# Level matrices of a blocked triangular inverse: X turned by VectorE, or X and its transpose both updated by TensorE products

## The chip, the cores and the metric

One Trainium2 chip (trn2), of which one core is used. The metric is the device time of one execution in microseconds, taken as the median of three runs. TensorE multiplies matrices, VectorE (DVE) and ScalarE (ACT) do elementwise work, GpSimd (POOL) helps with it, and SyncE (SP) issues the weight loads.

## The reference

The program computes two blocks of a network on 256 tokens of width 1024: six token mixers, each with a feed-forward part. The change lies in one mixer, the gated delta net, and there in its chunked form. Of that, this is what matters:

```python
# chunks of 64 tokens, 16 heads of width 128
a_strict = jnp.where(strict, jnp.einsum('bnhid,bnhjd->bnhij', k_beta, kc) * decay, 0.0)
lhs = a_strict + jnp.eye(GDN_CHUNK, dtype=f32)
u = lax.linalg.triangular_solve(lhs, vc * bch[..., None], left_side=True, lower=True, unit_diagonal=True)
w = lax.linalg.triangular_solve(lhs, k_beta * jnp.exp(gc)[..., None], left_side=True, lower=True, unit_diagonal=True)
...
def step(S, xs):
    u_n, w_n, qk_n, q_n, k_n, d_n = xs
    v_new = u_n - jnp.einsum('bhck,bhkv->bhcv', w_n, S)
    o_n = jnp.einsum('bhck,bhkv->bhcv', q_n, S) + jnp.einsum('bhij,bhjv->bhiv', qk_n, v_new)
    S = S * d_n[..., None, None] + jnp.einsum('bhck,bhcv->bhkv', k_n, v_new)
    return S, o_n
```

For each head and each chunk the inverse of the 64 x 64 unit triangular matrix `lhs` is wanted, in order to get `u` and `w` by products.

## The kernel before

All engines run one long program, each with its own instruction stream, ordered by semaphores. The weights come as 512 KB items of eight 128 x 128 tiles. ScalarE rounds each item to a high part (L102), GpSimd or VectorE subtracts to get a low part (L141, L124), and a product of a weight tile with an activation tile is three matmuls (L164, L165, L166).

The gated delta net (`gdn_heads`, L2638) walks over four groups of four heads (`hg`, 0 to 3), and in each over two halves of 128 tokens (`a`, 0 and 1), each with two chunks. Its TensorE stream is written by hand: between the steps of a group it calls `some(fill, n)`, which issues n weight tiles (3n matmuls) of the projections that the next group needs. So the big projections fill the time in which the other engines work on the small matrices. `some(fill, KT)` is 8 tiles or 24 matmuls, one item. What the fill of item m leaves in PSUM is read by VectorE in `taken(m)`: five operations of the convolution (`mixed`, L3221 to L3230) or one of the gate (`gate`, L3237). Two banks take turns, so the fill of an item waits until the item two before it has been read (`g.read`).

The inverse is built by doubling. `X` holds the inverse of the diagonal blocks of the level before, for four heads and four 32-row blocks at once, `XT` its transpose, and `MT[l - 1]` the transposed part of the matrix that joins blocks at level l. Levels 2 to 5 each do this, for a = 0 and a = 1:

- TensorE: M times X into PSUM bank a (L2958; 16 matmuls of 32 x 32 for each a, on the four tiles on the diagonal of the array).
- ScalarE: copies that to `Ps` (L3157).
- TensorE: X times Ps into the same bank (L2976; again 16 for each a). It reads XT as an operand, and so waits for both `g.pc` (Ps copied) and `g.xt` (XT made).
- VectorE: `X` minus that (L3357), for both a, and then the transposes of `X` to `XT` (L3370), for both a.

Level 1 needs no product: VectorE forms XT = I - MT[0] (L3353) and transposes it to X (L3365). At level 5 the transposes are written as eight pieces straight into the diagonal blocks of `inv` (L3374). Level 6 joins 32 to 64 with half as many matmuls (L2962, L2981). After the matmuls of each level comes one `some(fill, KT)` (at level 2 of groups 1 to 3 the sums of squares of the group before are put between its tiles, L2839), and one stands ahead of level 2, after the transposes of v and k (L2940, L2943). VectorE does `taken(F + l)` after each level, and `taken(F)` ahead of level 1; `F` is the first item of the group. Levels 1 and 2 on GpSimd and ScalarE bring other work: GpSimd makes MT of levels 2 to 5 (L3447) and scales keys (L3458), ScalarE scales values and keys (L3141, L3164), takes SiLU and squares of the group before (L3081, L3084) and, in the last group, makes high parts of finished heads (L3094).

Of the kernel before, what the change touches and what calls it, by code (L numbers as in the profile page):

```python
# [26 lines left out]
P = 128  # L27
# [2586 lines left out]
GB = 32  # L2614
# [14 lines left out]
def some(fill, n):  # L2629
    for _ in range(n):  # L2630
        next(fill, None)
# [6 lines left out]
def gdn_heads(k, ctx, v):  # L2638
# [86 lines left out]
    g.xt = k.sem("gdn_x_turned")  # L2725
# [82 lines left out]
    def _(pe):  # L2808
# [102 lines left out]
        for hg in range(NG):  # L2911
# [35 lines left out]
            some(fill, KT)  # L2947
            for l in levels[1:]:
                for a in range(2):
                    if l < LEVELS:  # L2950
                        pe.wait_ge(g.mt, 4 * hg + 2 + a + 1)
                    pe.wait_ge(g.x, 12 * hg + 2 * (l - 2) + a + 1)
                    for hh in range(HG):
                        at = slice(hh * GB, (hh + 1) * GB)
                        if l < LEVELS:
                            for r in range(P // GB):
                                b = block_of(r)
                                mm = pe.matmul(k.ps[b, a, at], MT[b, l - 1, a, hh, :], X[b, a, hh, :],  # L2958
# [6 lines left out]
                for a in range(2):  # L2965
                    pe.wait_ge(g.pc, 10 * hg + 2 * (l - 2) + a + 1)
                    pe.wait_ge(g.xt, 10 * hg + 2 * (l - 2) + a + 1)
                    if l == LEVELS:
                        pe.wait_ge(g.vc, U + a + 1)
                        pe.wait_ge(g.kc, U + a + 1)  # L2970
                    for hh in range(HG):
                        at = slice(hh * GB, (hh + 1) * GB)
                        if l < LEVELS:
                            for r in range(P // GB):
                                b = block_of(r)
                                mm = pe.matmul(k.ps[b, a, at], XT[b, a, hh, :], Ps[b, a, hh, :], start=True, stop=True,  # L2976
                                               tile_position=(GB * r, GB * r))
                        else:
                            for r in range(0, P // GB, 2):
                                b = block_of(r + 1)  # L2980
                                mm = pe.matmul(k.ps[block_of(r), 2 + a, at], Ps[b, a, hh, :], inv[b, a, hh, b], start=True, stop=True,  # L2981
                                               tile_position=(GB * (r + 1), GB * r))
                    mm.then_inc(g.px, 1)
# [71 lines left out]
    def _(act):  # L3055
# [62 lines left out]
        for hg in range(NG):  # L3118
# [33 lines left out]
            for l in levels[1:]:  # L3152
                for a in range(2):
                    act.wait_ge(g.p, 10 * hg + 2 * (l - 2) + a + 1)
# [43 lines left out]
    def _(dve):  # L3198
# [121 lines left out]
        for hg in range(NG):  # L3320
# [28 lines left out]
            for l in levels:  # L3349
                for a in range(2):  # L3350
                    if l == 1:
# [10 lines left out]
                for a in range(2):  # L3362
# [4 lines left out]
                    if l < LEVELS:  # L3367
                        dve.wait_ge(g.x, 12 * hg + 2 * (l - 1) + a + 1)
# [553 lines left out]
```

## Time and profile before

| | |
|---|---|
| median of 3 runs | 2479.29 us (2476.48 to 2482.38) |
| the profiled execution | 2482.38 us, span of the trace 2480.6 us |
| PE (TensorE matmul) busy | 2309.6 us, 93% of the span |
| DVE, ACT, POOL busy | 63%, 48%, 31% |
| share of the chain that ended last | PE 69%, DVE 8%, ACT 4%, issue 2% |
| mean granted TensorE clock | 0.962 of full speed |

The profile is one execution recorded by the hardware. It is read with the median beside it: the profiled execution was the slowest of the three. PE is the matmul side of TensorE and PEld its weight loads. Matmul ends are modelled, so a busy PE is not PE at its peak, and starts are the better measure. A matmul in float32 has two records of each kind. The row after "idle before" names the engine and line that ended the wait; "issue" means a wait for nothing that the profile shows.

### The profile page before, as it was taken

The page shows a single profiled execution, that of the slowest core. Times are in us where ns is not written, and L with a number is a line of the kernel's source. Part 1 is how long each engine was busy: PE and PEld are TensorE (multiplying, and loading weights), DVE is VectorE, ACT ScalarE, POOL GpSimd, SP SyncE. Part 2 cuts the span into 40 slices and gives each one's busy share as a digit, 9 for nine tenths or more (in the row PEclk, how much of TensorE's full clock was granted, in tenths as well). Part 3 has the DMA queues.
Part 4 walks back from the last instruction along what each step waited for, and adds up shares of the span by engine and source line. Part 5 has one row for each costly group of instructions (what it writes and reads, how often), then busy time and mean ns, then how long its engine had stood idle before and what let it go on. Part 6 is the DMA issues. An engine that isn't in the chain of part 4 may idle for free.

```text
span 2480.6 us, 52063 instructions
## 1 busy us (share of the span) xinstructions
PE 2309.6 (93%) x20530; PEld 2218.5 (89%) x20530; DVE 1563.7 (63%) x2768; ACT 1186.7 (48%) x1956; POOL 780.3 (31%) x682
## 2 busy tenths in 40 slices
PE   7899787999999998899999999899997899999998
PEld 6899776999978988899999999789997898988997
DVE  3779787566631776666566666847667665536665
ACT  4544654544444665544444356544444445534333
POOL 1211588100068554300000037750003565554000
PEclk9999888999999999999999999999998999988999
DMA  4575200455536453455345554335552222223552
GB/s 172 202 200 179 95 1 1 136 195 183 173 125 193 142 140 114 137 186 177 128 162 183 181 164 147 123 99 188 184 186 75 74 78 88 76 86 118 181 192 85
DMA packets 103604, 344.30 MB, mean 139 GB/s; under 512 B 16400, under 2 KB 22064, under 8 KB 102912
## 3 DMA queue, kind: packets, MB, share of 16 engines
q1 hardware_dynamic: 102560, 339.61, 42.2%
q0 software_dynamic: 864, 2.16, 0.4%
q8 instruction: 129, 2.11, 0.4%
q14 instruction: 51, 0.42, 0.1%
HBM read 340.56 MB, written 1.16 MB: 138 GB/s over the span
## 4 chain that ended last, share of the span: by engine, by line
PE 69%; DVE 8%; ACT 4%; issue 2%; SPq 0%; POOL 0%; DMA 0%; DVEq 0%; ACTq 0%; POOLq 0%
PE ps L164 20%; PE ps L165 19%; PE ps L166 19%; ACT hi L102 1%; PE ps L289 1%; PE ps L1571 1%; DVE dr_aq L3338 1%; PE ps L3025 1%; DVE h_low L328 1%; PE ps L2976 1%; PE ps L1581 1%; DVE reciprocal_root L356 0%; PE ps L3018 0%; DVE lo L124 0%; PE ps L1594 0%
## 5 line engine op out<-in xcount | busy, mean ns | idle before, releaser
L164 PE MATMUL ps<-h_high,hi 128*128 128x256 f32 x3384 | 994.5, 294 | 47.1 <-DVE h_low L328 28.5
L165 PE MATMUL ps<-h_low,hi 128*128 128x256 f32 x3384 | 970.6, 287 | 0.0
L166 PE MATMUL ps<-h_high,lo 128*128 128x256 f32 x3384 | 970.2, 287 | 0.0
L102 ACT ACTIVATE hi<-raw 128x1024 fp32r<-128x1024 f32 x623 | 647.8, 1052 | 372.7 <-PE ps L166 371.8
L164 PEld LDWEIGHTS ps<-h_high,hi 128*128 128x128 f32 x3384 | 662.4, 196 | 65.6 <-DVE h_low L328 33.5
L165 PEld LDWEIGHTS ps<-h_low,hi 128*128 128x128 f32 x3384 | 663.2, 196 | 0.7
L166 PEld LDWEIGHTS ps<-h_high,lo 128*128 128x128 f32 x3384 | 662.3, 196 | 0.0
L124 DVE TENSOR_TENSOR lo<-raw,hi 128x1024 fp32r<-128x1024 f32 x422 | 509.7, 1224 | 214.4 <-ACT hi L102 213.9
L141 POOL TENSOR_TENSOR lo<-raw,hi 128x512 fp32r<-128x512 f32 x384 | 495.5, 1316 | 284.0 <-ACT hi L102 283.4
L164 PE MATMUL ps<-hidden_high,hi 128*128 128x256 f32 x1088 | 307.0, 282 | 5.0 <-DVE lo L124 3.3
L165 PE MATMUL ps<-hidden_low,hi 128*128 128x256 f32 x1088 | 308.6, 284 | 0.0
L166 PE MATMUL ps<-hidden_high,lo 128*128 128x256 f32 x1088 | 308.1, 283 | 0.0
L515 ACT ACTIVATE h<-h 128x256 f32<-128x256 f32 x132 | 55.1, 418 | 382.4 <-DVE h L532 382.4
L124 POOL TENSOR_TENSOR lo<-raw,hi 128x1024 fp32r<-128x1024 f32 x9 | 21.5, 2400 | 628.5 <-ACT hi L102 623.7
L164 PEld LDWEIGHTS ps<-hidden_high,hi 128*128 128x128 f32 x1088 | 207.7, 191 | 6.5 <-issue 4.4
L165 PEld LDWEIGHTS ps<-hidden_low,hi 128*128 128x128 f32 x1088 | 205.1, 189 | 0.0
L166 PEld LDWEIGHTS ps<-hidden_high,lo 128*128 128x128 f32 x1088 | 205.1, 188 | 0.0
L313 POOL TENSOR_TENSOR h<-h 128x256 f32<-128x256 f32 x36 | 27.6, 766 | 338.2 <-ACT h L278 335.4
L532 DVE TENSOR_TENSOR h<-ps,reciprocal_root 128x256 f32<-128x256 f32 x132 | 56.0, 424 | 111.7 <-PE ps L166 107.3
L1283 POOL TENSOR_TENSOR s_parts<-s_g,s_cw 128x512 f32<-128x512 f32 x64 | 80.7, 1283 | 19.8 <-DVE s_g L1266 11.9
L538 DVE TENSOR_TENSOR hidden_high<-h 128x256 fp32r<-128x256 f32 x132 | 57.0, 432 | 30.6 <-ACT h L515 30.6
L1167 PE MATMUL ps<-s_parts,s_cT 128*32 128x128 f32 x256 | 41.0, 313 | 31.2 <-POOL s_parts L1289 31.2
(470 smaller groups left out, 3278.2 us busy)
## 6 DMA issues: line engine op xcount, KB each, us to landing
raw<-in_weights SPq DMA_DIRECT2D x623, 512.0 KB, 3.5
at_bias<-bias_group SPq DMA_DIRECT2D x64, 64.0 KB, 2.8
consts<-in_consts SPq DMA_DIRECT2D x1, 1506.5 KB, 8.4
x<-in_x SPq DMA_DIRECT2D x1, 1024.0 KB, 4.8
s_cT<-in_s_b SPq DMA_DIRECT2D x1, 1024.0 KB, 7.5
s_cw<-in_s_c SPq DMA_DIRECT2D x1, 1024.0 KB, 9.5
s_parts<-in_s_bn SPq DMA_DIRECT2D x4, 256.0 KB, 9.3
s_cT<-s_rows POOLq DMA_DIRECT2D x16, 64.0 KB, 9.6
```

Source lines behind the costliest of these rows:

```text
L102: act.activation(k.hi[:, item % CUT, :], k.raw[:, item % RAW, :], ACT.Copy).then_inc(k.item_rounded, 1)
L124: engine.tensor_tensor(k.lo[:, item % CUT, :], k.raw[:, item % RAW, :], k.hi[:, item % CUT, :].bitcast(F32), ALU.subtract)\
L141: ins = pool.tensor_tensor(k.lo[:, item % CUT, at], k.raw[:, item % RAW, at], k.hi[:, item % CUT, at].bitcast(F32), ALU.subtract)
L164: pe.matmul(out, wh, xh, start=start, stop=False, **more)
L165: pe.matmul(out, wh, xl, start=False, stop=False, **more)
L166: return pe.matmul(out, wl, xh, start=False, stop=stop, **more)
L313: pool.tensor_tensor(k.h[:, 0, :], k.h[:, 0, :], k.h[:, j, :], ALU.add).then_inc(k.sq_added.s, 1)
L515: act.activation(silu[:, b % 2, :], gate[:, b % 2, :], ACT.Silu).then_inc(k.silu_done.s, 1)
L532: dve.tensor_tensor(gate[:, b % 2, :], k.ps[:, gates[b % 2], 0:T], k.rs[:, 0, :], ALU.mult).then_inc(k.gate_done.s, 1)
L538: dve.tensor_tensor(hid_h[:, b % 2, :], silu[:, b % 2, :], up[:, b % 2, :], ALU.mult)
L1167: pe.matmul(k.ps[32 * j:32 * j + 32, 2 + kt % 2, near:near + C], t.cT[:, 0, v, cidx(kt, j, d), :, :].rearrange("p a b -> p (a b)"), H[:, q ...
L1283: ins = pool.tensor_tensor(prod[:, a, :, :], spread(g[:, s, a:a + 1, :], 1, 2), tab[:, q % 3, :, :], ALU.mult)
```

## The change

At every level TensorE now makes both X and its transpose, and VectorE no longer transposes.

- Level 1 gets a TensorE step of its own: MT[0] times the identity (32 matmuls for both a), which gives M in PSUM; VectorE forms X = I - M and XT = I - MT[0] from the two. The `some(fill, KT)` that stood ahead of the loop now comes after this step.
- At levels 2 to 5 the product X times Ps is followed by its mirror, Ps times XT, into PSUM bank 2 + a: 16 more matmuls for each a. VectorE subtracts each from X and from XT. At level 5 the second subtraction writes the diagonal blocks of `inv` in eight pieces.
- The semaphore `g.xt` is gone. `g.x` now counts both matrices, for one a after the other. The waits for `g.vc` and `g.kc` (values and keys read from banks 2 and 3) move from level 6 to level 2. The counts of `g.p` grow by two a group.

```diff
--- before.py
+++ after.py
@@ -2722,7 +2722,6 @@
     g.pc = k.sem("gdn_m_x_copied")
     g.px = k.sem("gdn_x_m_x")
     g.x = k.sem("gdn_x_updated")
-    g.xt = k.sem("gdn_x_turned")
     g.u = k.sem("gdn_u_in_psum")
     g.w = k.sem("gdn_w_in_psum")
     g.uc = k.sem("gdn_u_copied")
@@ -2944,43 +2943,47 @@
                 mm.then_inc(g.kt, 1)
                 if a == 0 and hg:
                     some(fill, KT)
-            some(fill, KT)
-            for l in levels[1:]:
+            for l in levels:
                 for a in range(2):
                     if l < LEVELS:
-                        pe.wait_ge(g.mt, 4 * hg + 2 + a + 1)
-                    pe.wait_ge(g.x, 12 * hg + 2 * (l - 2) + a + 1)
+                        pe.wait_ge(g.mt, 4 * hg + (2 if l > 1 else 0) + a + 1)
+                    if l > 1:
+                        pe.wait_ge(g.x, 12 * hg + 2 * (l - 2) + a + 1)
                     for hh in range(HG):
                         at = slice(hh * GB, (hh + 1) * GB)
                         if l < LEVELS:
                             for r in range(P // GB):
                                 b = block_of(r)
-                                mm = pe.matmul(k.ps[b, a, at], MT[b, l - 1, a, hh, :], X[b, a, hh, :],
+                                mm = pe.matmul(k.ps[b, a, at], MT[b, l - 1, a, hh, :], ident[b, b] if l == 1 else X[b, a, hh, :],
                                                start=True, stop=True, tile_position=(GB * r, GB * r))
                         else:
                             for r in range(0, P // GB, 2):
                                 mm = pe.matmul(k.ps[block_of(r + 1), a, at], AQ[block_of(r), a, hh, 0, GB:2 * GB], X[block_of(r), a, hh, :],
                                                start=True, stop=True, tile_position=(GB * r, GB * (r + 1)))
                     mm.then_inc(g.p, 1)
-                for a in range(2):
-                    pe.wait_ge(g.pc, 10 * hg + 2 * (l - 2) + a + 1)
-                    pe.wait_ge(g.xt, 10 * hg + 2 * (l - 2) + a + 1)
-                    if l == LEVELS:
-                        pe.wait_ge(g.vc, U + a + 1)
-                        pe.wait_ge(g.kc, U + a + 1)
-                    for hh in range(HG):
-                        at = slice(hh * GB, (hh + 1) * GB)
-                        if l < LEVELS:
-                            for r in range(P // GB):
-                                b = block_of(r)
-                                mm = pe.matmul(k.ps[b, a, at], XT[b, a, hh, :], Ps[b, a, hh, :], start=True, stop=True,
-                                               tile_position=(GB * r, GB * r))
-                        else:
-                            for r in range(0, P // GB, 2):
-                                b = block_of(r + 1)
-                                mm = pe.matmul(k.ps[block_of(r), 2 + a, at], Ps[b, a, hh, :], inv[b, a, hh, b], start=True, stop=True,
-                                               tile_position=(GB * (r + 1), GB * r))
-                    mm.then_inc(g.px, 1)
+                if l > 1:
+                    for a in range(2):
+                        pe.wait_ge(g.pc, 10 * hg + 2 * (l - 2) + a + 1)
+                        if l == 2:
+                            pe.wait_ge(g.vc, U + 1)
+                            pe.wait_ge(g.kc, U + 1)
+                        for hh in range(HG):
+                            at = slice(hh * GB, (hh + 1) * GB)
+                            if l < LEVELS:
+                                for r in range(P // GB):
+                                    b = block_of(r)
+                                    pe.matmul(k.ps[b, a, at], XT[b, a, hh, :], Ps[b, a, hh, :], start=True, stop=True,
+                                              tile_position=(GB * r, GB * r))
+                                for r in range(P // GB):
+                                    b = block_of(r)
+                                    mm = pe.matmul(k.ps[b, 2 + a, at], Ps[b, a, hh, :], XT[b, a, hh, :], start=True, stop=True,
+                                                   tile_position=(GB * r, GB * r))
+                            else:
+                                for r in range(0, P // GB, 2):
+                                    b = block_of(r + 1)
+                                    mm = pe.matmul(k.ps[block_of(r), 2 + a, at], Ps[b, a, hh, :], inv[b, a, hh, b], start=True, stop=True,
+                                                   tile_position=(GB * (r + 1), GB * r))
+                        mm.then_inc(g.px, 1)
                 if hg and l == 2:
                     pe.wait_ge(g.vc, U + 2)
                     pe.wait_ge(g.kc, U + 2)
@@ -3151,7 +3154,7 @@
             rounded(F, F + 1)
             for l in levels[1:]:
                 for a in range(2):
-                    act.wait_ge(g.p, 10 * hg + 2 * (l - 2) + a + 1)
+                    act.wait_ge(g.p, 12 * hg + 2 * (l - 1) + a + 1)
                     if l > 2 or hg:
                         act.wait_ge(g.px, 10 * hg + 2 * (l - 3) + a + 1)
                     act.activation(Ps[:, a, :, :], packed(a), ACT.Copy).then_inc(g.pc, 1)
@@ -3349,30 +3352,25 @@
             for l in levels:
                 for a in range(2):
                     if l == 1:
+                        dve.wait_ge(g.p, 12 * hg + a + 1)
                         dve.wait_ge(g.mt, 4 * hg + a + 1)
-                        dve.tensor_tensor(XT[:, a, :, :], idb, MT[:, 0, a, :, :], ALU.subtract).then_inc(g.xt, 1)
+                        dve.tensor_tensor(X[:, a, :, :], idb, packed(a), ALU.subtract)
+                        dve.tensor_tensor(XT[:, a, :, :], idb, MT[:, 0, a, :, :], ALU.subtract).then_inc(g.x, 1)
                         continue
                     dve.wait_ge(g.px, 10 * hg + 2 * (l - 2) + a + 1)
                     if l < LEVELS:
-                        dve.tensor_tensor(X[:, a, :, :], X[:, a, :, :], packed(a), ALU.subtract).then_inc(g.x, 1)
+                        dve.tensor_tensor(X[:, a, :, :], X[:, a, :, :], packed(a), ALU.subtract)
+                    if l < LEVELS - 1:
+                        dve.tensor_tensor(XT[:, a, :, :], XT[:, a, :, :], packed(2 + a), ALU.subtract).then_inc(g.x, 1)
+                    elif l == LEVELS - 1:
+                        for r in range(P // GB):
+                            b = block_of(r)
+                            ins = dve.tensor_tensor(inv[b, a, :, b], XT[b, a, :, :], packed(2 + a)[b, :, :], ALU.subtract)
+                        ins.then_inc(g.x, 1)
                     else:
                         for r in range(0, P // GB, 2):
                             ins = dve.tensor_scalar(inv[block_of(r), a, :, block_of(r + 1)], packed(2 + a)[block_of(r), :, :], -1.0, None, ALU.mult)
                         ins.then_inc(g.x, 1)
-                for a in range(2):
-                    if l == 1:
-                        dve.wait_ge(g.xt, 10 * hg + a + 1)
-                        dve.transpose(X[:, a, :, :], XT[:, a, :, :]).then_inc(g.x, 1)
-                        continue
-                    if l < LEVELS:
-                        dve.wait_ge(g.x, 12 * hg + 2 * (l - 1) + a + 1)
-                    if l < LEVELS - 1:
-                        dve.transpose(XT[:, a, :, :], X[:, a, :, :]).then_inc(g.xt, 1)
-                    elif l == LEVELS - 1:
-                        for r in range(P // GB):
-                            b = block_of(r)
-                            ins = dve.transpose(inv[b, a, :, b], X[b, a, :, :])
-                        ins.then_inc(g.xt, 1)
                 if hg and l == 3:
                     head_variance(hg - 1)
                 if hg and l == 5:
```

## Rows read from the trace of the kernel before

**Rows 1.** Busy time by stretch: levels 2 to 6 of the four groups, sum line

```profile
sum 131.72, PE 123.45 PEld 116.62 DVE 78.63 ACT 61.80 POOL 84.89; mean PE 30.86 PEld 29.15 DVE 19.66 ACT 15.45 POOL 21.22
```

**Rows 2.** Timeline, level 2 of group 0 (start, duration, engine)

```profile
1943.29 0.64 PEld L2958 LDWEIGHTS ps<-dr_x,dr_mt 32*32 32x32 f32 x64 [0.16 <-issue]
...
1944.15 0.64 PEld L2976 LDWEIGHTS ps<-dr_ps,dr_xt 32*32 32x32 f32 x64 [0.22 <-ACT dr_ps L3157]
...
1944.68 0.58 DVE L3357 TENSOR_TENSOR dr_x<-dr_x,ps 128x128 f32<-128x128 f32 x2 [3.51 <-PE ps L2976]
1944.84 0.19 PEld L164 LDWEIGHTS ps<-h_high,hi 128*128 128x128 f32 x1
...
1947.60 0.48 DVE L3230 SCALAR_TENSOR_TENSOR gdn_qk<-conv_in,vec,ps 128x256 f32<-128x256 f32 x1
...
1947.89 0.64 PEld L2958 LDWEIGHTS ps<-dr_x,dr_mt 32*32 32x32 f32 x64
```

**Rows 3.** Groups by line, VectorE, 1925 to 2215 us

```profile
L3338 DVE TENSOR_TENSOR dr_aq<-dr_e,ps 32x128 f32<-32x128 f32 x48 | 13.5, 281 | 0.5
...
L3357 DVE TENSOR_TENSOR dr_x<-dr_x,ps 128x128 f32<-128x128 f32 x32 | 9.2, 288 | 38.4 <-PE ps L2976 37.9
...
L3370 DVE STREAM_TRANSPOSE dr_xt<-dr_x 128x128 f32<-128x128 f32 x24 | 6.0, 287 | 0.0
```

**Rows 4.** Timeline, ahead of level 2 of group 1

```profile
2007.81 0.29 DVE L3347 TENSOR_TENSOR dr_mt<-dr_aq,consts 128x128 f32<-128x128 f32 x1
2007.95 0.25 PEld L2943 LDWEIGHTS ps<-consts,gdn_qk 128*128 128x128 f32 x2
...
2010.04 0.48 DVE L3230 SCALAR_TENSOR_TENSOR gdn_qk<-conv_in,vec,ps 128x256 f32<-128x256 f32 x1
...
2010.58 0.39 PE L164 MATMUL ps<-h_high,hi 128*128 128x256 f32 x1 [2.14 <-DVE gdn_qk L3230]
```

**Rows 5.** Timeline, level 5 of group 2

```profile
2109.48 0.25 PE L2976 MATMUL ps<-dr_ps,dr_xt 32*32 32x32 f32 x5 [1.18 <-issue]
```

**Rows 6.** Timeline, group 3, ahead of level 2 to the fill after level 3

```profile
2161.88 0.39 PE L164 MATMUL ps<-h_high,hi 128*128 128x256 f32 x1
...
2168.14 0.81 PEld L2976 LDWEIGHTS ps<-dr_ps,dr_xt 32*32 32x32 f32 x64 [2.56 <-ACT dr_ps L3157]
...
2178.90 0.94 PEld L2976 LDWEIGHTS ps<-dr_ps,dr_xt 32*32 32x32 f32 x64
...
2181.24 0.28 PEld L164 LDWEIGHTS ps<-hidden_high,hi 128*128 128x128 f32 x1 [1.41 <-DVE gdn_z L3237]
```

**Rows 7.** Busy time by stretch: length, PE to POOL, then granted clock, DMA

```profile
1937.94:1943.10 5.16, 5.16 (x24) 5.16 (x24) 3.09 (x9) 0.00 (x0) 5.16 (x8) 0.50 0.00 0
2010.58:2014.90 4.32, 4.32 (x23) 4.32 (x24) 3.10 (x9) 3.34 (x4) 2.94 (x5) 0.60 0.00 0
2085.98:2090.40 4.42, 4.42 (x24) 4.42 (x24) 3.10 (x9) 3.35 (x4) 3.04 (x5) 0.61 0.00 0
2109.67:2114.00 4.33, 4.33 (x27) 4.33 (x24) 4.00 (x13) 0.00 (x0) 1.67 (x2) 0.61 0.32 110
2168.14:2185.97 17.83, 16.55 (x256) 16.03 (x256) 6.28 (x16) 6.12 (x17) 11.68 (x12) 0.52 0.23 71
2232.46:2240.90 8.44, 8.44 (x46) 8.44 (x46) 0.43 (x3) 3.46 (x4) 4.06 (x4) 0.60 0.25 74
```

**Rows 8.** Groups by line, 1925 to 2215 us: busy, mean ns, idle before

```profile
L2976 PE MATMUL ps<-dr_ps,dr_xt 32*32 32x32 f32 x1024 | 13.2, 198 | 5.3 <-ACT dr_ps L3157 2.5 <-issue 1.4
L2958 PE MATMUL ps<-dr_x,dr_mt 32*32 32x32 f32 x1024 | 12.6, 197 | 0.3 <-issue 0.3
...
L2976 PEld LDWEIGHTS ps<-dr_ps,dr_xt 32*32 32x32 f32 x1024 | 11.2, 110 | 7.3 <-ACT dr_ps L3157 5.6 <-issue 1.6
L2958 PEld LDWEIGHTS ps<-dr_x,dr_mt 32*32 32x32 f32 x1024 | 10.7, 108 | 2.6 <-issue 0.8
```

**Rows 9.** Waits of PE in total, 1925 to 2215 us (us, times, longest)

```profile
PE ps L164 <- DVE gdn_qk L3230: 8.6, 3, 4.3
```

## The prediction, made before the changed kernel was run

> **What bounds the kernel now.** I read the page first: TensorE is busy for 93% of the span and holds 69% of the chain that ended last. That is an average, so I then asked for the busy time of the stretches that hold levels 2 to 6 of the four groups. There TensorE is busy for 123.45 of 131.72 us and VectorE for 78.63 [rows 1]: the reader is to see that TensorE sets the pace in just the stage that the change touches. The timeline of one level shows how. From the start of one M times X to the next is 1947.89 - 1943.29 = 4.60 us: 0.64 us of weight loads for 64 records (32 float32 matmuls), a wait of 0.22 us for ScalarE's copy, 0.64 us for X times Ps, then the fill, whose first load starts at 1944.84 and which runs up to the next level [rows 2]. VectorE is not late anywhere in it: its last operation of the convolution ends at 1947.60 + 0.48 = 1948.08, before the next product for it to subtract is there, and over all levels it waits 37.9 us for those products [rows 3]. So what is taken off VectorE buys nothing here by itself, and what is put on TensorE is paid.
>
> The next views are those of the exceptions: the waits of TensorE ahead of level 2 [rows 4], a wait with "issue" as its cause in group 2 [rows 5], the last group [rows 6], and the granted clock [rows 7].
>
> **Levels 2 to 5, TensorE.** Each gets one more batch of 32 small matmuls, for 4 levels and 4 groups: 16 batches. One batch is the same 64 records as X times Ps, on the same four tiles of the array. The price of one more is its pitch, since a batch behind a batch hides the end of the first: 64 load records in 0.64 us, 10 ns each [rows 2]. In group 3 levels 2 and 3 ran at a lower granted clock, and the batch took 0.81 and 0.94 us there [rows 6]. The sum is 14 x 0.64 + 0.81 + 0.94 = 10.7 us. From below it is 16 x 0.64 = 10.2 us; from above, the mean PE busy time of a batch with its tail, 13.2 / 16 = 0.82 us [rows 8], or 13.2 us. I take 10.7, because the new batch stands directly behind its twin without a wait between. Nothing can hide it: the one wait near by, 0.22 us for the copy, stands ahead of the first half (a = 0), and the new half comes after it.
>
> The rows have four tiles working side by side: 64 records in 0.64 us, while one record's load takes 110 ns by the mean [rows 8]. The Trainium skill, in "TensorEngine Tiling (Array Packing)", section Instruction Overhead, says that every matmul has an overhead of about 60 cycles and that tiling a dimension that is already small gains nothing. Taken one by one, its 60 cycles at 2.4 GHz would be, as an estimate, 25 ns a record, 1.6 us a batch and 25.6 us for the 16. The trace does not agree for these four tiles, at 10 ns a record, and the sum goes by the trace.
>
> **Level 1, TensorE.** Four more batches of 0.64 us. In group 1 the transposes of k are issued by 2007.95 + 0.25 = 2008.20, MT[0] of a = 1 is there at 2007.81 + 0.29 = 2008.10, and the fill waits for `taken(F)` until 2010.58, an idle time of 2.14 us [rows 4]. The batch ends near 2009.0 and is hidden by that wait. The waits of the same kind add up to 8.6 us over groups 0, 1 and 2 [rows 9], and I take them all to cover it. In group 3 the fill starts at 2161.88 with no wait, so the batch pushes it back by 0.64 us; but X times Ps of level 2 then waits 2.56 us for ScalarE, which is late with the squares and high parts of the group before and isn't moved by this batch [rows 6]. So it is hidden there too: 0 us. With the covers gone it would be 4 x 0.64 = 2.6 us.
>
> **VectorE.** Two subtractions of 288 ns at a pitch of 0.29 us take the place of two transposes at a pitch of 0.25 (6.0 / 24), and at level 5 eight subtractions of 32 partitions (281 ns, L3338) that of eight pieces of transpose [rows 3]. The difference is under 0.1 us a level. X of a = 0 is due 0.32 us later, since its semaphore now comes after 32 matmuls and not 16; `taken` then starts later by about 0.5 us, and the fill by 0.64. The next level waits for XT as well as X, and at level 5 for all of the pieces: 0.64 + 0.2 + 0.29 + 4 x 0.29 + 0.29 + 4 x 0.29 = 3.7 us after the start of X times Ps, against 1.28 us of matmuls and a fill of 1947.89 - 1944.84 = 3.05 us. This is covered with 0.6 us to spare: 0 us. If it were short in all four groups, it would cost some tenths in each.
>
> **One place where VectorE's chain is on the path.** After level 3 of group 3 the fill waits 1.41 us for the gate (L3237) [rows 6], which VectorE does after X and both transposes. After the change what follows the last product is X and XT of a = 1, 0.58 us, in place of X of a = 1 and both transposes, 0.29 + 0.50: -0.2 us.
>
> **The moved waits.** The wait for `g.vc` and `g.kc` at level 2 holds up the X times Ps of that level and all that is queued behind it on TensorE. ScalarE copies v and k right behind TensorE's transposes, which are issued by 2008.20 in group 1, and level 2 comes only after the fill that starts at 2010.58 [rows 4]: 0 us. No DMA is added and none moved.
>
> **Instruction supply.** Two waits of X times Ps, 1.4 us together, and one of M times X, 0.3 us, have "issue" as their cause [rows 8]; the longest, 1.18 us, falls in the middle of a batch [rows 5]. The small matmuls are the densest stretch of instructions. There are 2304 such matmul records now (1024 + 1024, and at level 6, with half as many for a group, 256), and 1280 are added: 1.7 / 2304 x 1280 = +0.9 us. The bounds are -1.5 us (none is left) and what the third rival gives.
>
> **The sum.** 10.7 + 0 + 0 - 0.2 + 0 + 0.9 = +11.4 us. Against the profiled execution, 2482.4 us, this is 2493.8. That execution is 3.1 us over the median of 2479.3, so for a median I expect 2479.3 + 11.4 = 2490.7 us.
>
> **The rivals.** A difference of 0.2%, 5.0 us, is about what a measurement of this kernel can tell from no change.
>
> *The clock falls inside the levels.* In the loop TensorE now goes 0.64 + 0.22 + 0.64, with the gaps at both ends some 1.75 us, between two fills; this becomes 2.4 us. In group 1 an idle time of 2.14 us was followed by a stretch at a granted clock near 0.5, that is 1.2 GHz, for most of 4.32 us, and in group 2 the same; in group 2 level 5, a 1.18 us gap within the small batches was followed by another [rows 4, 5, 7]. If the small matmuls hold the clock up hardly more than idleness does, 2.4 us is enough. Against it speaks that no level without such a gap lost the clock. A fill of 24 matmuls took 5.16 us at 0.50 [rows 7] and takes 3.05 at full clock: 2.1 us each. Four to eight levels hit give +8 to +17 us, 2499 to 2508 us. The Trainium skill, in "TensorE: Matmul & The Clock Gate", section HAM oscillation, describes a kernel of short matmul bursts between waits whose clock falls again in every round; whether small matmuls keep the clock up like large ones, no row here shows.
>
> *Instruction supply gives out.* The burst without a fill grows from 256 to 384 instruction records (loads and matmuls). If stalls like the 1.18 us one come in four more levels, each with a slow stretch behind it (4.33 us at 0.61 [rows 7] is 0.78 of it at half clock, so 1.7 us lost), this is 4 x 2.9 = +12 more: 2502 us.
>
> *The clock stays up (the other sign).* Of a stretch with the mean granted clock c, (1 - c) / 0.5 is at half clock. The six slow stretches [rows 7] so hold 5.2 + 3.5 + 3.4 + 3.4 + 17.1 + 6.8 = 39 us of it; half of it, 19.7 us, is lost by them, less about 1 us of idleness. The level 1 batch breaks up the idle time that precedes the first three, and shifts the rest. If the 17.8 us stretch of group 3 shrinks to 4 us, that gives back 6 to 7 us and the result is near +5, 2484 us, on the edge of no change. If all six went, it would be 11.4 - 18.7 = -7, 2472 us and faster. It decides from 16.4 us given back. For it speaks that the drops follow short gaps; against it, that a gap of 1.5 us remains in groups 1 and 2 and about as much in group 0.
>
> *The change doesn't do what it says.* If VectorE's transposes were what TensorE waited for, taking them away would pay. The rows speak against it: TensorE's only waits inside the levels are for ScalarE's copy and for "issue" [rows 8].
>
> **How the numbers follow.** The plain sum, 2486 to 2496 us: 0.61. The clock inside the levels: 0.15. Instruction supply: 0.08. Part of the slow stretches saved, near 2480 to 2484 us: 0.10. All of them saved, faster: 0.04. A wait on VectorE after all, so that the gain pays for the work, no change: 0.02. The range of 2483 to 2505 us holds the first case, most of the second and third and the edge of the fourth, about 0.82. Faster 0.04, within 0.2% 0.12, slower 0.84.
>
> **What the changed profile would show.** A new group of 1024 records on the line of Ps times XT with 10 to 11 us of load time; one level of group 0 in 5.24 us and not 4.60; a level 1 batch of 256 records in all, starting before the first fill, whose start keeps its place behind L3230; VectorE still waiting for the products. I would be wrong if the level stayed near 4.6 us, if the records of the two batches overlapped so that a pair took less than 1.28 us, if next-level products waited for VectorE, or if the granted clock in the levels differed from before.

## The result: 1.6% slower, and the profile after

The changed kernel takes 2515.62 us (median of 4 runs, 2511.0 to 2520.26) against 2477.89 us (4 runs, 2473.28 to 2482.38): a ratio of 1.0156 with a 95% interval of 1.0136 to 1.0178. That is 37.7 us more; +11.4 us were forecast, and 2515.62 lies outside the range of 2483 to 2505 us. The direction was right, and the size was missed by a factor of three.

The profiled execution of after took 2515.1 us with a span of 2513.3 (before: 2482.4 and 2480.6). The page of after, summary and chain:

```profile
span 2513.3 us, 54591 instructions
...
PE 2324.7 (92%) x21810; PEld 2234.8 (89%) x21810; DVE 1557.7 (62%) x2768; ACT 1187.2 (47%) x1956; POOL 784.3 (31%) x682
...
PE 69%; DVE 7%; ACT 4%; issue 2%; POOL 0%; DMA 0%; SPq 0%; DVEq 0%; ACTq 0%; POOLq 0%
```

TensorE's share fell by a point while it had 1280 matmuls more to do, so new work alone does not make up the 32.7 us of span. The chain names "issue" for 2% in both kernels: two digits of a share don't show what follows. Groups by line of after, 1925 to 2250 us (busy, mean ns, idle before), against [rows 3, 8]:

```profile
L2979 PE MATMUL ps<-dr_xt,dr_ps 32*32 32x32 f32 x1024 | 23.6, 201 | 14.7 <-issue 14.7
L2975 PE MATMUL ps<-dr_ps,dr_xt 32*32 32x32 f32 x1024 | 23.4, 203 | 7.1 <-issue 3.9 <-ACT dr_ps L3160 1.9
...
L3362 DVE TENSOR_TENSOR dr_x<-dr_x,ps 128x128 f32<-128x128 f32 x32 | 9.2, 287 | 70.7 <-PE ps L2979 70.2
...
L2957 PE MATMUL ps<-consts,dr_mt 32*32 32x32 f32 x256 | 3.6, 205 | 1.4 <-DVE dr_mt L3350 1.4
```

L2975 and L2979 alternate four and four, so each group's busy time covers the other's, and the two must not be added. What is new is the idle time before them. The waits of TensorE in the same stretch (us, times, longest), where [rows 8] had 1.4 and 0.3 us of issue and [rows 9] 8.6 us:

```profile
PE ps L2979 <- issue: 14.7, 8, 2.8
PE ps L164 <- DVE gdn_qk L3233: 4.7, 3, 1.8
PE ps L2975 <- issue: 3.9, 3, 1.9
...
PE ps L166 <- issue: 1.1, 2, 0.8
```

Waits for issue are 14.7 + 3.9 + 1.1 = 19.7 us, 13 times, in place of 1.7. The wait views name nothing that releases them. Where they fall is seen in the timeline, level 2 of group 0:

```profile
1942.61 0.26 PE L2975 MATMUL ps<-dr_ps,dr_xt 32*32 32x32 f32 x8
...
1946.25 0.27 PE L2979 MATMUL ps<-dr_xt,dr_ps 32*32 32x32 f32 x3 [2.47 <-issue]
...
1946.71 0.58 PE L164 MATMUL ps<-h_high,hi 128*128 128x256 f32 x1
```

The stall comes near the end of the pair of batches, in the middle of a block of four, and the fill behind it starts at half speed: 0.58 us for its first matmul, where the same one of the kernel before took 0.38 us:

```profile
1944.84 0.38 PE L164 MATMUL ps<-h_high,hi 128*128 128x256 f32 x1
```

The next level of the same group has no stall until its fill is running, and then one of 0.50 us in the weight loads:

```profile
1952.06 0.64 PEld L2957 LDWEIGHTS ps<-dr_x,dr_mt 32*32 32x32 f32 x64 [0.15 <-issue]
1952.92 0.15 PEld L2975 LDWEIGHTS ps<-dr_ps,dr_xt 32*32 32x32 f32 x8 [0.22 <-ACT dr_ps L3160]
...
1954.16 0.19 PEld L164 LDWEIGHTS ps<-h_high,hi 128*128 128x128 f32 x1
...
1956.75 0.19 PEld L166 LDWEIGHTS ps<-h_high,lo 128*128 128x128 f32 x1 [0.50 <-issue]
...
1957.78 0.64 PEld L2957 LDWEIGHTS ps<-dr_x,dr_mt 32*32 32x32 f32 x64
```

From the first load of X times Ps to that of the fill is 1954.16 - 1952.92 = 1.24 us (forecast 1.28), and the level takes 5.72 us, 5.22 without the 0.50 us (forecast 5.24).

The granted clock of after (length, PE busy, clock, DMA share, GB/s), slow stretches, the level just shown with its 0.50 us stall (1952.06), levels 1 to 5 of group 1 (2018.00), and last the stage from its first transpose to the last matmul of level 6 in group 3:

```profile
1945.00:1952.00 7.00, 5.75 (x45) 0.51 0.22 77
1952.06:1957.78 5.72, 5.31 (x218) 1.00 0.02 3
1968.90:1972.40 3.50, 3.50 (x19) 0.51 0.43 154
2018.00:2050.00 32.00, 24.43 (x952) 1.00 0.21 69
2050.00:2054.30 4.30, 4.30 (x26) 0.60 0.38 126
2112.60:2122.40 9.80, 9.67 (x219) 0.50 0.17 61
2136.40:2143.00 6.60, 6.28 (x81) 0.50 0.24 82
2197.80:2218.10 20.30, 18.22 (x319) 0.50 0.25 80
1928.30:2233.10 304.80, 272.29 (x5262) 0.90 0.22 73
```

The same stage of before:

```profile
1929.90:2198.80 268.90, 250.18 (x3984) 0.93 0.25 82
```

So the stage grew by 304.8 - 268.9 = 35.9 us, and the rest of the span is 3.2 us shorter. The parts, from rows: the 16 mirror batches, 10.7 us as forecast (their measured pitch is the forecast one or slightly less); waits for issue, 19.7 - 1.7 = 18.0; and the lower clock. By (1 - c) / 0.5 the time at half clock goes from 0.07 / 0.5 x 268.9 = 37.6 us to 0.10 / 0.5 x 304.8 = 61.0. TensorE is busy for 93% of the slow stretches shown here and for 96% of those of [rows 7] that lie in the stage; half of what is so busy was lost, (61.0 x 0.93 - 37.6 x 0.96) / 2 = 10.3 us. The clock has two digits, so this is an estimate, good to 2 or 3 us. Level 1 adds nothing: the wait for the convolution is 8.6 - 4.7 = 3.9 us shorter, and in its place stand four batches of 0.64 us and a new wait of 1.4 us for MT (L2957). The parts make 39.0 us against 35.9 measured, a difference about as large as what the clock leaves open.

The view of DMAs tells what the stalls wait for. It has two queues for instructions, q8 and q14; from one kernel to the other only q8 has more packets. In the 2.47 us of the stall above (1943.78 to 1946.25) it shows

```profile
q8 instruction: 1, 0.02, 2.4%
```

which is one packet; its share of the time of 16 DMA engines is 2.4%, so it took 0.024 x 16 x 2.47 = 0.95 us. Shorter windows put its start at 1944.0, so TensorE goes on about 1.3 us after its end. Each of the 13 stalls of this stage ends that way, 1.2 to 1.5 us after the end of a q8 packet and 2.2 to 2.8 us after its start, and so do the three of the kernel before. What comes in such a packet can be counted. The page has 139 of them in place of 129, for 1280 more loads and 1280 more matmuls: 256 instructions each. And between a stall of after and the next in the same group lie 127, 254 or 381 matmuls, and as many loads to within one, so always one, two or three times 127 (1956.76 to 1960.14: 127; 1946.25 to 1956.75: 254; 2123.67 to 2136.71: 381). TensorE's instructions come in blocks of about 256, and a stall is the end of a block whose successor is not there yet. At 10 ns for a load and its matmul a block lasts 1.3 us within the small matmuls, less than the 2.2 to 2.8 us that the next needs.

### The profile page after: what moved, and what is told of

Same layout as the page of the kernel before. It is cut to its first block, busy times and chain, and to the rows that moved or that the text cites. A ratio compares the mean times of both kernels' runs of the same rounds, so it can differ in the third digit from the quotient of the medians.

```text
span 2513.3 us, 54591 instructions
## 1 busy us (share of the span) xinstructions
PE 2324.7 (92%) x21810; PEld 2234.8 (89%) x21810; DVE 1557.7 (62%) x2768; ACT 1187.2 (47%) x1956; POOL 784.3 (31%) x682
## 4 chain that ended last, share of the span: by engine, by line
PE 69%; DVE 7%; ACT 4%; issue 2%; POOL 0%; DMA 0%; SPq 0%; DVEq 0%; ACTq 0%; POOLq 0%
PE ps L164 20%; PE ps L165 19%; PE ps L166 19%; ACT hi L102 1%; PE ps L289 1%; PE ps L1571 1%; DVE dr_aq L3341 1%; PE ps L2975 1%; PE ps L3028 1%; DVE h_low L328 1%; PE ps L1581 0%; PE ps L3021 0%; PE ps L2979 0%; PE ps L1594 0%; DVE lo L124 0%
## 5 line engine op out<-in xcount | busy, mean ns | idle before, releaser
L166 PE MATMUL ps<-h_high,lo 128*128 128x256 f32 x3384 | 971.9, 287 | 1.1 <-issue 1.1
L166 PEld LDWEIGHTS ps<-h_high,lo 128*128 128x128 f32 x3384 | 663.9, 196 | 1.5 <-issue 1.5
L166 PE MATMUL ps<-hidden_high,lo 128*128 128x256 f32 x1088 | 308.4, 283 | 0.0
L124 POOL TENSOR_TENSOR lo<-raw,hi 128x1024 fp32r<-128x1024 f32 x9 | 21.4, 2397 | 629.2 <-ACT hi L102 624.4
L166 PEld LDWEIGHTS ps<-hidden_high,lo 128*128 128x128 f32 x1088 | 205.4, 189 | 0.0
```

Of the source, the lines that this page charges most:

```text
L124: engine.tensor_tensor(k.lo[:, item % CUT, :], k.raw[:, item % RAW, :], k.hi[:, item % CUT, :].bitcast(F32), ALU.subtract)\
L166: return pe.matmul(out, wl, xh, start=False, stop=stop, **more)
```

## The experiments

Each ratio is to the kernel before, run on the same chip in the same rounds, with its 95% interval. Differences in us are between medians and can lie 2 us beside what the ratio gives. "Issue waits" are TensorE's waits for issue in this stage, from the view of waits. The question was what a stall depends on: work of TensorE, number of instructions in one burst, VectorE's new program, or the weight DMAs beside it. The kernels with added matmuls (3, 4, 11 and 13) also carry the change's move of two waits to level 2.

### 1 and 2. Level 1 alone, and the mirrors alone

e1_level1_only: before, with the identity product at level 1 and none of the rest.

```diff
+            for a in range(2):
+                pe.wait_ge(g.mt, 4 * hg + a + 1)
+                ... pe.matmul(k.ps[b, a, at], MT[b, 0, a, hh, :], ident[b, b], ...)
+                mm.then_inc(g.p, 1)
             some(fill, KT)
...
-                        dve.transpose(X[:, a, :, :], XT[:, a, :, :])
+                        dve.tensor_tensor(X[:, a, :, :], idb, packed(a), ALU.subtract)
```

> Only the level 1 product is added to the kernel before; levels 2 to 5 keep their transposes. Supply theory (the cost is TensorE waiting for instructions in the dense stretches of small matmuls, with slow clock behind it): level 1 is 256 records in a stretch that is idle anyway and is followed by a fill, so the time is within 3 us of before. Rival (the added TensorE step at level 1 with its wait for MT[0] is what costs, by moving the first fill or the clock): +10 us or more.

Measured: 2473.37 us against 2476.6, ratio 0.9991 (0.9979 to 1.0003): no change. The wait for the convolution's readout fell from 8.6 to 4.7 us, so the batch is hidden in it.

e2_mirrors_only: after, with level 1 as before.

```diff
-            for l in levels:
+            some(fill, KT)
+            for l in levels[1:]:
...
-                        dve.tensor_tensor(X[:, a, :, :], idb, packed(a), ALU.subtract)
+                        dve.transpose(X[:, a, :, :], XT[:, a, :, :])
```

> The mirrors of levels 2 to 5 alone; level 1 as before. Supply theory: nearly the whole loss, +30 to +37 us, with 10 or more waits for issue within the batches. Rival (level 1): less than half of it.

Measured: 2509.68 us, ratio 1.0139 (1.0122 to 1.0156), +33.1 us. Issue waits 7.0 + 6.5 + 1.9 = 15.4 us. Nearly all of the 37.7 us is in the mirrors of levels 2 to 5.

### 3 and 4. TensorE time without the records, and records without VectorE

e3_time_dose: before, with three float32 128x128 matmuls of the identity behind each X times Ps of levels 2 to 5, meant to have the TensorE time of a mirror batch, in 3 matmuls instead of 32.

```diff
+                    if l < LEVELS:
+                        for i in range(2 - a):
+                            mm = pe.matmul(k.ps[:, 2 + a, i * P:(i + 1) * P], ident, ident, start=True, stop=True)
                     mm.then_inc(g.px, 1)
```

> The kernel before, with three 128 x 128 float32 matmuls of the identity in place of each mirror batch: about the same TensorE time (6 records at 0.11 us = 0.66 us a level, 10.6 us in all) but 12 instruction records and not 128; their result is not used. Supply theory: +10 to +13 us and no new waits for issue. Rival (TensorE time and the longer stretch without a fill lose the clock by themselves): +25 us or more.

Measured: 2487.61 us, ratio 1.0037 (1.0018 to 1.0057), +11.0 us. A group, the starts of two levels, and the stage of this kernel:

```profile
L2976 PE MATMUL ps<-dr_ps,dr_xt 32*32 32x32 f32 x1024 | 15.3, 199 | 3.8 <-ACT dr_ps L3160 2.5
...
1947.94 0.64 PEld L2958 LDWEIGHTS ps<-dr_x,dr_mt 32*32 32x32 f32 x64
...
1953.50 0.64 PEld L2958 LDWEIGHTS ps<-dr_x,dr_mt 32*32 32x32 f32 x64
...
1928.90:2212.40 283.50, 265.68 (x4078) 0.93 0.24 78
```

A level takes 1953.50 - 1947.94 = 5.56 us, 0.96 more than in [rows 2], so the three matmuls are not the equal of a mirror batch but half as long again: 15.4 us for the 16, and the stage grew by 14.6. That the median rose by only 11.0, the number of the plain sum, is luck; the runs of this kernel lie 14 us apart. The point stands all the more: with more TensorE time but few instructions TensorE has no wait for issue, and the clock stays at before's 0.93. Longer time away from the fill costs no clock if it is spent in large matmuls; what small ones do to it this run can't tell.

e4_record_dose: before, with the mirror matmuls issued and their result left unused; VectorE's program is that of before.

```diff
                                 mm = pe.matmul(k.ps[b, a, at], XT[b, a, hh, :], Ps[b, a, hh, :], ...)
+                            for r in range(P // GB):
+                                b = block_of(r)
+                                mm = pe.matmul(k.ps[b, 2 + a, at], Ps[b, a, hh, :], XT[b, a, hh, :], ...)
```

> The kernel before with the 16 mirror batches added and not used: VectorE works as before, with its transposes. Supply theory: the same loss as the mirrors, +28 to +37 us, since VectorE has no part in it. Rival (the loss comes from VectorE's new order, X then XT for one a after the other, or from its PSUM reads): about +11 us, the bare TensorE time.

Measured: 2509.45 us, ratio 1.0142 (1.0122 to 1.0162), +32.9 us. Its waits and its stage:

```profile
PE ps L2976 <- issue: 11.7, 6, 3.4
...
PE ps L2980 <- issue: 4.7, 3, 1.8
...
PE ps L165 <- issue: 0.2, 1, 0.2
...
1924.60:2228.20 303.60, 269.85 (x5008) 0.90 0.23 73
```

The records alone give the whole loss of e2, with 16.6 us of issue waits and the clock of after. VectorE has no part in it that can be measured. Runs 3 and 4 together are the core of the case: e4 adds less TensorE time than e3, and is 22 us slower.

### 5 and 6. The fill in two halves

Half of each fill is put between M times X and X times Ps, so that no burst of small matmuls is longer than the pair (in 13 of the 16 levels; level 2 of groups 1 to 3 stays as it was). Here e5_split_fill on after; e6_split_fill_before is the same on before, for the price of splitting itself.

```diff
                     mm.then_inc(g.p, 1)
+                if l > 2 or l == 2 and not hg:
+                    some(fill, KT // 2)
...
-                    some(fill, KT)
+                    some(fill, KT // 2)
```

> The changed kernel with the fill of each level cut in two: half of it (12 matmuls) between M X and X Ps, half behind the mirrors. Same instructions, but the stretch of small matmuls is cut from 384 instruction records to 128 and 256 in 13 of 16 levels. Burst theory (the supply runs out because a stretch is too dense for too long): waits for issue fall from 19.7 us to under 6, and the time to before +10 to +18 us. Rival (only the number of instructions counts): the waits stay above 14 us and the time stays at +30 us or more.

> The same cut of the fill in the kernel before, without mirrors: bursts of 256 records become two of 128, and the wait of 0.22 us for the copy of Ps is covered. Burst theory: the 1.7 us of waits for issue go, with the slow stretch behind one of them, and 0.2 us a level: 3 to 7 us faster. Rival: within 2 us of before, or slower by a wait of the next level for VectorE.

Measured: e5 2504.65 us, ratio 1.0112 (1.0094 to 1.013); e6 2487.42 us, ratio 1.0042 (1.0026 to 1.0058). The split itself cost 9 us where I had expected a gain of 3 to 7: ScalarE's copy of Ps is late for 4.6 us and not 2.5, and a new wait of 4.4 us for the norms' variance appears. Against that base the change costs 2504.65 - 2487.42 = 17.2 us, not 37.7. Issue waits of e5:

```profile
PE ps L2981 <- issue: 4.5, 4, 1.7
...
PE ps L2977 <- issue: 2.9, 2, 2.1
...
PE ps L2957 <- issue: 2.5, 4, 0.9
```

With 0.2 us at L166 that is 10.1 us, half of after's 19.7. Under 6 us were expected, and a time 10 to 18 us over before; it is 26.2 over. So burst length matters, but it is not all: with no burst above 256 records in 13 levels, as in before, the waits are still far above before's 1.7 us.

### 7 and 8. An eighth of the weight traffic

Each weight load of this stage brings only the first 128 of 1024 columns; seven eighths of its weights are left out, and the arithmetic and its instruction count stay. e7_small_loads_after is after so changed, e8_small_loads_before is before.

```diff
-                sp.dma_start(k.raw[:, (first + s) % RAW, :], k.weights[bass.ds(at, 1), :, :]...)
+                sp.dma_start(k.raw[:, (first + s) % RAW, 0:w], k.weights[bass.ds(at, 1), :, 0:w]...)
...
-        loads(k, sp, first, n_all)
+        loads(k, sp, first, n_all, 128)
```

> The changed kernel with each weight load of the gated delta net cut to an eighth (columns 0 to 127 of 1024; the rest of each item is left as it was, so seven eighths of this stage's weights are left out). To be read against the kernel before with the same cut. Contention theory (instruction fetches queue behind 512 KB weight transfers): waits for issue under 5 us, and the distance to its partner is 10 to 14 us. Rival (the supply is too slow for the burst by itself): waits of 14 us or more, distance 28 us or more.

> The kernel before with the same cut of the weight loads, as partner of the run above. Both theories: within 5 us of before, a few us faster if its two waits for issue go too.

Measured: e7 2511.37 us, ratio 1.0145 (1.0125 to 1.0165); e8 2477.08 us, ratio 0.9998 (0.9985 to 1.001). The distance is 34.3 us. In e7 the DMAs moved 12 GB/s through the stage and the waits were nearly those of after:

```profile
PE ps L2979 <- issue: 12.8, 8, 2.1
...
PE ps L2975 <- issue: 2.5, 2, 1.6
...
1920.00:2260.00 340.00, 309.36 (x5592) 0.92 0.04 12
```

So weight traffic is not what holds the instructions up: that theory fell.

### 9 and 10. The waits behind the clock of group 1 to 3

e9_read_first, on before, reads the convolution's result (`taken(F)`) between VectorE's two halves of AQ, to shorten the 8.6 us of [rows 9]. e10_read_first_copy_first also lets ScalarE make its Ps copy of group 3 ahead of two high parts and a rounding.

```diff
-            taken(F)
+                if a == 0:
+                    taken(F)
--- e10 as well
-            if not more:
-                out_high(0, 2)
-            rounded(F, F + 1)
+            if more:
+                rounded(F, F + 1)
...
+                if l == 2 and not more:
+                    out_high(0, 2)
+                    rounded(F, F + 1)
```

> The kernel before, with taken(F) between the two halves (a = 0, a = 1) of the work on AQ and MT[0], so that the first fill of a group doesn't wait for it. The trace of before has waits of 8.6 us for it in three groups, with slow stretches behind them. Expected: 4 to 9 us faster. Rival (the second half of MT and X comes 2.5 us later and level 2 waits for it instead): within 3 us of before.

> The same, and in the last group ScalarE copies Ps of level 2 ahead of two high parts and one rounding (1.75 us), for which X Ps waits 2.5 us before a slow stretch of 17 us. Expected: 3 to 8 us faster than the run above. Rival (the clock stays low there anyway, because the wait only shrinks to about 1 us): under 2 us.

Measured: e9 2480.09 us against 2476.33, ratio 1.0011 (0.9995 to 1.0028); e10 2474.15, ratio 0.999 (0.9977 to 1.0004). In e9 the wait fell from 8.6 to 1.9 us as meant, but others came for it: 4.4 us for ScalarE's copy (2.5 before), 1.8 for X, 4.0 for issue, and the clock stayed at 0.92. My expectation of a gain failed. e10 lies 5.9 us below e9, within the 3 to 8 expected, but the intervals of the two ratios overlap, and against the kernel before neither is a change. A wait of TensorE removed by moving work ahead on VectorE came back as a wait for what that work had delayed.

### 11 and 13. The same records apart, and half of them

e11_dose_apart puts the 32 added matmuls of e4 as a block of their own in the middle of the fill. e13_half_record_dose adds e4's mirrors for a = 0 alone, so a burst goes from 256 records to 320 and not 384.

```diff
--- e11
+                    for i in range(KT):
+                        some(fill, 1)
+                        if l < LEVELS and i == 3:
+                            dose()
--- e13
+                            for r in range(P // GB if a == 0 else 0):
+                                mm = pe.matmul(k.ps[b, 2 + a, at], Ps[b, a, hh, :], XT[b, a, hh, :], ...)
```

> The kernel before with as many small matmuls as the mirrors added (32 a level at levels 2 to 5, of the identity, not used), but as a block of its own in the middle of the fill. The same number of instruction records as in the run with the mirrors added and not used, in a stretch of 128 between fills. Burst theory: waits for issue under 4 us and +11 to +16 us (10.7 of TensorE time and some tenths for the change of shape). Rival (the number of records decides, wherever they stand): waits of 14 us or more and +30 us.

> The kernel before with the unused mirrors for a = 0 alone: half of the records of the full dose, a burst of 320 instruction records in place of 384. TensorE time alone would be +5 us. Burst theory, steep: waits for issue of 4 to 7 us, +10 to +14 us. Linear rival: half of the full dose, waits of 9 us, +16 us.

Measured: e11 2496.01 us, ratio 1.0072 (1.0052 to 1.0092), +19.7 us, issue waits 7.3 us (both above the +11 to +16 and the 4 us that the burst theory allowed, and far below its rival's +30 and 14); e13 2489.48 us against 2477.97, ratio 1.004 (1.0022 to 1.0058), +11.5 us:

```profile
PE ps L2976 <- issue: 4.7, 4, 2.4
...
PE ps L164 <- issue: 0.9, 2, 0.6
```

One burst of 256, 320 and 384 records in a level (before, e13, e4) gives 1.7, 5.6 and 16.6 us of issue waits in the stage and 0, +11.5 and +32.9 us of time. The second 64 records cost 21.4 us, nearly twice what the first did, and 11.0 us of waits against 3.9 (each wait from one profiled execution). Apart from the burst, the same number as in e4 costs less than half the waits, though not nothing: total number counts too. The blocks found above fit this, though no run moved their edges: the stalls of e4, e13 and e11 also end 1.2 to 1.6 us after a q8 packet, and a longer burst more often meets the end of a block, or a second one, before the next has come.

### 12. A version that is faster than both

e12_level1_copy_first is e1's level 1 product, with ScalarE's Ps copy of group 3 ahead of the high parts (the second edit of e10). X and XT of levels 2 to 5 are as before.

```diff
+                        dve.tensor_tensor(X[:, a, :, :], idb, packed(a), ALU.subtract)
...
+                if l == 2 and not more:
+                    out_high(0, 2)
+                    rounded(F, F + 1)
```

> The level 1 product alone, and in the last group ScalarE's copy of Ps at level 2 ahead of two high parts and one rounding. Level 1 alone measured 0.9991 of before, within its interval of no change. Expected: 2 to 6 us faster than before, if the 2.5 us wait of the last group and part of its 17 us of slow clock go. Rival: no change that can be measured.

Measured: 2468.41 us (2467.61 to 2468.89) against 2477.97, ratio 0.9963 (0.995 to 0.9976), 9.6 us faster. Loads in group 3, then the clock:

```profile
2161.91 0.64 PEld L2985 LDWEIGHTS ps<-dr_ps,dr_xt 32*32 32x32 f32 x64 [0.44 <-ACT dr_ps L3165]
...
2168.26 0.64 PEld L2985 LDWEIGHTS ps<-dr_ps,dr_xt 32*32 32x32 f32 x64 [0.22 <-ACT dr_ps L3165]
...
2167.40:2180.00 12.60, 11.11 (x369) 0.86 0.38 128
1925.80:2187.50 261.70, 246.41 (x4240) 0.97 0.26 84
```

The 2.56 us wait of [rows 6] is 0.44 us here. The batches that took 0.81 and 0.94 us there take 0.64, and of the slow stretch of 17.83 us behind them [rows 7], 17.1 us at half clock, 0.14 / 0.5 x 12.60 = 3.5 us are left. The stage's clock is 0.97 and not 0.93. At half clock the stage spends 15.7 us and not 37.6, half of which difference is 11 us. That is an estimate from two-digit means, and more than the 268.9 - 261.7 = 7.2 us by which the stage itself is shorter in the traces, though the waits for the copy shrank as well: the clock is likely the larger part of the gain, and how much of it is not shown. The reordering alone was not run, so how the 9.6 us divide between the two edits is open; e1 and e10, each with one of them (and e10 with another besides), were both within no change.

## Why the prediction was wrong, step by step

- **What bounds the stage: right.** TensorE sets the pace; VectorE waits for products still more, 70.2 us against 37.9 of [rows 3].
- **Levels 2 to 5, 10.7 us: right.** A pair of batches takes 1.24 us for 1.28, a level 5.22 for 5.24. The Trainium skill's 60 cycles a matmul ("TensorEngine Tiling (Array Packing)", Instruction Overhead), which the prediction had set beside the trace, would have made the 16 batches an estimated 25.6 us; the 1.24 us for 128 records here is again near 10 ns a record, and the trace still does not agree. The excess over the sum lies in waits, not in the matmuls.
- **Level 1, 0 us: right.** e1 is within no change; the wait for the convolution shrank by 3.9 us, and the batches with their new wait for MT took as much.
- **VectorE and the moved waits, 0 us: right.** e4, with VectorE as before, is as slow as e2.
- **The gate chain, -0.2 us:** by the waits of PE it is 1.1 us now and 1.3 before, as forecast. Too small to show in the time.
- **Instruction supply, +0.9 us: this step failed.** It measured 18.0 us, and about 10 us of clock lost, by estimate, came on top, for which the sum had no term. The step took the 1.7 us of before as a rate for each record and scaled it by their number. The runs show a strongly bent curve in the length of the burst: 1.7, 5.6, 16.6 us for 256, 320 and 384 records. The unit is not the record but the block of 256 instructions, which the small matmuls use up in 1.3 us and which takes 2.2 to 2.8 us to come. The 1.18 us stall of [rows 5], in the middle of a batch, stood at such an edge, and it too ends 1.4 us after a q8 packet; the mean of the waits said nothing of the slope. It had a rival of its own, instruction supply gives out, at a chance of 0.08 and 12 us more. That was the right mechanism, with too few stalls: 13 of 1.5 us each, not four of 1.2.
- **The rival of the clock: refuted as stated, but it has its share.** The level of 1952.06 to 1957.78, with 2.4 us between two fills, kept 1.00, and so did all of group 1 from 2018 to 2050. The clock fell behind the five longest stalls: 0.51 after 2.47 us, 0.51 after 2.04, 0.60 after 2.58, 0.50 after 1.95, 0.50 at 2136.40 after 2.83. Behind those of 0.30 to 1.56 us it stayed up, except for one of 1.01 us that lies in a slow stretch already. No length decides it: in [rows 5, 7] a stall of 1.18 us was followed by 0.61, and in e4 one of 2.01 us (ending at 1955.96) by no fall. The prediction had named a changed clock in the levels as a sign of being wrong, and this sign came.
- **The clock stays up:** not in this change. e12 shows that it can be had: 0.97 and 9.6 us.

Two questions stay open. The views show that a stall ends with the arrival of a block of instructions, but not when the block is asked for, nor what the 1.2 to 1.5 us behind the packet go to; no run moved the edges of the blocks against the bursts, which would test it directly. And the clock's part of the loss is worked out from two-digit means, not measured by itself.

## What to carry to other kernels

Look at where the few waits for "issue" lie before you add small instructions, and whether a packet of the instruction queue ends just before them: if so in the densest burst, supply is at its edge there, and 25 or 50% more in that burst costs far more than in proportion. A long stall can cost twice, once as idle time and again as the half clock behind it. Work was cheaper here in few large instructions than in many small ones (11 against 33 us, though the large ones took more engine time). Shortening TensorE's longest idle gap can pay, as in e12, or come back as another wait, as in e9.

## What the runs showed of the hardware

- Small float32 matmuls on four diagonal tiles run at 10 ns for a load and its matmul, and at that density TensorE can run out of instructions: 13 stalls of 0.3 to 2.8 us in one stage, unchanged in kind (15.9 us in all) with the DMAs at 12 GB/s in place of 73.
- The instructions come in packets of queue q8, 256 instructions in each by the counts above. A packet took 0.9 to 1.5 us, and a waiting TensorE went on 1.2 to 1.5 us after its end, in 13 of 13 stalls of after.
- Once fallen, the granted clock stayed at 0.50 for 20.3 us of after's group 3 (2197.8 to 2218.1), with TensorE busy for 18.22 us of it in small and large matmuls mixed. This stretch began behind the wait of 1.9 us for ScalarE's copy, as the 17.83 us of [rows 7] did. The Trainium skill, in "TensorE: Matmul & The Clock Gate", section HAM oscillation, describes matmul bursts between waits whose clock falls anew each round; five of the 13 stalls here were followed by such a fall, with waits for instructions in the place of waits for data.
